# Expert weights of a mixture of experts: gate and up loaded in whole rows, each load behind two splits

## The chip, the cores and the metric

The kernel runs as one program on one core of a Trainium2 chip. The metric is device time in microseconds (us) of one execution, from the first to the last instruction and what lies around them. Five engines work side by side, each on its own list of instructions: TensorE (PE in the profile; its weight loads are PEld), VectorE (DVE), ScalarE (ACT), GpSimd (POOL) and SyncE (SP), which here only issues transfers. Semaphores order them. Transfers are carried by 16 DMA engines that all queues share.

## The reference, cut to what matters

One decoder layer on 2048 tokens of width 1024, float32. A token mixer comes first (projection, pooling, windowed attention, output projection); then a mixture of 32 experts, each token going to two of them. The change touches only the experts:

```python
def run_block(args):            # one block of 128 tokens, all of one expert e
    tok, e = args
    xb = h[tok]
    a = xb @ w_gate[e]          # 128 x 1024 by 1024 x 512
    u = xb @ w_up[e]
    return (jax.nn.silu(a) * u) @ w_down[e]   # 128 x 512 by 512 x 1024
```

An expert has as many blocks as its tokens need, and each block's rows, times the tokens' shares, are added to the tokens' sums.

## The kernel before

The experts' stage walks a list of blocks. For these inputs there are 47 blocks for 32 experts; most experts have one block, the others two or more. Matrices are multiplied in three passes of split numbers: every weight part is split into a rounded high part (`cut_high` on ACT, L1718) and the remainder (`cut_low` on DVE, L1724), and PE takes hi by hi, hi by lo and lo by hi.

**Parts.** An expert's weights lie in 12 parts. Parts 0 to 7 hold gate and up together: part `g = 4 * half + kp` has 256 of the 1024 rows (`kp`) and 256 of the 512 columns (`half`). Parts 8 to 11 are 128 rows each of the down matrix, 1024 columns wide. The unsplit numbers are in `raw_gu` and `raw_d`, one copy of each; the split ones in `hi_gu`, `lo_gu`, `hi_d`, `lo_d`, also one copy of each.

**Loads.** SP brings one expert ahead (`load`, L1729): for each part in turn it waits until the part's `cut_low` is done (`lo_ready`), so that the raw buffer is free, and issues the part's transfers: two of 256 KB for parts 0 to 7 (gate and up, L1441), one of 512 KB for parts 8 to 11 (L1444). A row of a gate or up transfer is 256 columns, 1 KB, in DRAM. The first expert's loads are issued in the stage before (`route`).

**A block.** In the last block of an expert, ACT and DVE also split the next expert's parts, each part as soon as PE has used the old one (`used`). ACT's order is written out by hand: SiLU of half 0, parts 0 and 1, the transposed hidden half 0, part 2, SiLU of half 1, the first half of the next block's tokens, hidden half 1, part 3, the second half of the tokens, parts 4 to 11, and last `ys`, the block's output times its shares (L1912). DVE follows in the same order. ACT and DVE wait in order: a part that has not landed (`part_loaded`) holds everything behind it. PE multiplies half 0, half 1, turns hidden halves and the next tokens in between, and ends with the down matrix.

**GpSimd.** It gathers the tokens of the block after next (L1774), issued when PE has turned the second half of the next block's tokens, and adds `ys` to the sum in DRAM by an indirect transfer that reads and writes (L1778, the scatter), issued when `ys` is done. Both go over the same 16 DMA engines (queue q0; SP's loads are q1).

Below, "a splitting block" is a block in which the next expert's parts are split, and "a run" is a series of splitting blocks one right after the other. Blocks are counted from 0.

Of the kernel before, what the change touches and what calls it, by code (L numbers as in the profile page):

```python
# [5 lines left out]
P = 128  # L6
D = 1024
# [14 lines left out]
DE = 512  # L22
KE = DE // P
# [15 lines left out]
ds = bass.ds  # L39
# [1393 lines left out]
                take_logits(LAST)  # L1433


def load_part(eng, g, e, raw_gu, raw_d, w_gate, w_up, w_down, loaded):

    if g < GU:
        half, kp = divmod(g, 4)
        for m, w in enumerate((w_gate, w_up)):  # L1440
            eng.dma_start(raw_gu[:, g, m, :, :], w[0, ds(e, 1), ds(kp * 2 * P, 2 * P), ds(half * H2, H2)]  # L1441
                          .rearrange("e (k p) f -> p (e k) f", p=P)).then_inc(loaded, 16)
    else:
        eng.dma_start(raw_d[:, g - GU, :], w_down[0, ds(e, 1), ds((g - GU) * P, P), :].rearrange("e p f -> p (e f)")  # L1444
                      ).then_inc(loaded, 16)

H2 = DE // 2  # L1450
GU, PARTS = 8, 12


def x1_part(t, raw_gu, raw_d):
    return raw_gu[:, t, :, :, :].rearrange("p m k f -> p (m k f)") if t < GU else raw_d[:, t - GU, :]


def route(nc, logits, choice, ident, table, slot_rows, slot_place, slot_share, raw_gu, raw_d, w_gate, w_up, w_down):
# [10 lines left out]
    with ExitStack() as ctx:  # L1469
        s = Scope(nc, ctx, "route")  # L1470
# [9 lines left out]
        gmax, top, pick, both, prefix = (choice[n] for n in ("gmax", "top", "pick", "both", "prefix"))  # L1480
# [23 lines left out]
        with nc.Block() as block:  # L1504
# [44 lines left out]

            @block.sync  # L1550
            def _(sp):
                for g in range(PARTS):
                    load_part(sp, g, 0, raw_gu, raw_d, w_gate, w_up, w_down, first_loaded)
                sp.wait_ge(first_loaded, 16 * (2 * GU + KE))

            @block.scalar
            def _(act):
# [85 lines left out]
def experts(nc, table, slot_rows, slot_place, slot_share, ident, h_dram, raw_gu, raw_d, w_gate, w_up, w_down, y_sum, x1_dram,  # L1643
# [7 lines left out]
    with ExitStack() as ctx:  # L1651
        s = Scope(nc, ctx, "moe")
# [12 lines left out]
        p_turn = s.ps("p_turn", [P, 2, 512])  # L1665
        p_gu = s.ps("p_gu", [P, 2, 2, 512])
        p_y = s.ps("p_y", [P, 2, 512])
        part_loaded = [s.sem(f"part_loaded{g}") for g in range(PARTS)]
        hi_ready = [s.sem(f"hi_ready{g}") for g in range(PARTS)]
        lo_ready = [s.sem(f"lo_ready{g}") for g in range(PARTS)]  # L1670
        used = [s.sem(f"used{g}") for g in range(PARTS)]
# [30 lines left out]
            return count  # L1702

        def raw_part(g):
            return raw_gu[:, g, :, :, :] if g < GU else raw_d[:, g - GU, :]

        def hi_part(g):
            return hi_gu[:, g, :, :, :] if g < GU else hi_d[:, g - GU, :]
# [3 lines left out]

        def cut_high(act, g, n, b):

            act.wait_ge(part_loaded[g], (32 if g < GU else 16) * n)
            if b is not None:
                act.wait_ge(used[g], b + 1)
            nc.scalar.activation(hi_part(g), raw_part(g), ACT.Copy).then_inc(hi_ready[g], 1)  # L1718
# [7 lines left out]
        with nc.Block() as block:  # L1726
            @block.sync
            def _(sp):
                def load(e, before):  # L1729

                    for g in range(PARTS):
                        sp.wait_ge(lo_ready[g], before)
                        load_part(sp, g, e, raw_gu, raw_d, w_gate, w_up, w_down, part_loaded[g])

                for g in range(PARTS):
                    sp.sem_inc(part_loaded[g], 32 if g < GU else 16)  # L1736

                def reload(b):
                    with sp.If(entry(sp, 1, b, 1) > 0):
                        load(entry(sp, 0, b, NE - 1), entry(sp, 2, b, NE))  # L1740

                sp.dma_start(mod[:, :], gate_dram.partition_broadcast(P)).then_inc(mod_loaded, 16)
                count = by_blocks(sp, reload)

                cut = entry(sp, 2, NB, NE) + 1
                for g in range(PARTS):
                    sp.wait_ge(lo_ready[g], cut)
                    sp.dma_start(x1_part(g, raw_gu, raw_d), x1_dram[ds(g * P, P), :]).then_inc(x1_loaded, 16)

                def load_y(t):  # L1750
                    sp.dma_start(y_tile(t), y_sum[ds(t * P, P), :]).then_inc(y_loaded[t % RING], 16)

                sp.wait_ge(added, 16 * count + 16)
                for t in range(RING):
                    load_y(t)
                for t in range(TILES):
                    sp.wait_ge(summed, t + 1)
                    sp.dma_start(out[0, ds(t * P, P), :], y_tile(t)).then_inc(y_stored[t % RING], 16)
                    if t < TILES - PARTS:
                        sp.dma_start(x1_part(t, raw_gu, raw_d), x1_dram[ds((PARTS + t) * P, P), :]).then_inc(late_loaded[t], 16)  # L1760
                    if 1 <= t and t - 1 + RING < TILES:
                        sp.wait_ge(y_stored[(t - 1) % RING], 16 * ((t - 1) // RING + 1))
                        load_y(t - 1 + RING)
                for i in range(RING):
                    sp.wait_ge(y_stored[i], 16 * len(range(i, TILES, RING)))
# [239 lines left out]
def build(nc, x, c, w_ada, b_ada, g_pre_mix, g_post_mix, g_pre_ffn, g_post_ffn, w_in, w_pool_group, pool_scale,  # L2005
# [14 lines left out]
    with ExitStack() as ctx:  # L2020
        def top(name, shape, dt=F32, side="left"):
            return ctx.enter_context(nc.sbuf_tensor(name, shape, dt, side=side))

        ident = top("ident", [P, P])
        constants(nc, ident)
        ahead = ExitStack()
        first_qk = ahead.enter_context(nc.sbuf_tensor("first_qk", [P, 2, SEQ], F32, side="right"))
        with ExitStack() as mixer:
            h_hi = mixer.enter_context(nc.sbuf_tensor("h_hi", [P, KD, SEQ], F32R))
            h_lo = mixer.enter_context(nc.sbuf_tensor("h_lo", [P, KD, SEQ], F32R))  # L2030
            project(nc, x, c, g_pre_mix, ident, w_in, w_ada, h_hi, h_lo, proj, b_ada, (g_post_mix, g_pre_ffn, g_post_ffn), mod_dram, y_sum, w_branch_pool,
                    w_branch_att, w_out, branch_cut, out_cut, first_qk)
        table, slot_rows = top("table", [1, 4, NB + 1], I32), top("slot_rows", [P, NB + 2], I32)
        slot_place, slot_share = top("slot_place", [P, NB], I32), top("slot_share", [P, NB])
        logits = top("logits", [P, TILES, NR])
        with ExitStack() as mixed:
            def mid(name, shape, dt=F32):
                return mixed.enter_context(nc.sbuf_tensor(name, shape, dt))

            wb_hi, wb_lo = mid("wb_hi", [P, KP_MIX, D], F32R), mid("wb_lo", [P, KP_MIX, D], F32R)  # L2040
            wg, scale = mid("wg", [P, POOL_TILES, P]), mid("pool_scale", [P, POOL_TILES])
            pooled = mid("pooled", [P, POOL_TILES, 512])
            wr, rbias = mid("wr", [P, KD, NR]), mid("rbias", [P, NR])
            attend(nc, proj, ident, att, branch_cut, w_pool_group, pool_scale, wb_hi, wb_lo, wg, scale, pooled,
                   w_group_router, w_expert_router, b_group_router, b_expert_router, wr, rbias, first_qk)
            ahead.close()
            with ExitStack() as late:
                def right(name, shape):
                    return late.enter_context(nc.sbuf_tensor(name, shape, F32R, side="right"))

                y = late.enter_context(nc.psum_tensor("y", [P, 2, D], F32))
                wo_hi, wo_lo = right("wo_hi", [P, EARLY_K, D]), right("wo_lo", [P, EARLY_K, D])
                z_hi, z_lo = right("z_hi", [P, 2, POOL_TILES, 512]), right("z_lo", [P, 2, POOL_TILES, 512])
                merge(nc, proj, att, ident, wb_hi, wb_lo, wg, scale, pooled, z_hi, z_lo, out_cut, wo_hi, wo_lo, merged, y)
                choice = {n: mid(f"choice_{n}", shape)[tuple(slice(None) for _ in shape)] for n, shape in (
                    ("iota_e", [P, NE]), ("gmax", [P, TILES]), ("gtmp", [P, TILES, EG]), ("sel", [P, TILES]), ("el", [P, BATCH, NE]),
                    ("etmp", [P, BATCH, NE]), ("top", [P, 2, TILES]), ("pick", [P, 2, TILES, NE]), ("both", [P, TILES, NE]),
                    ("prefix", [P, TILES + 1, NE]))}
                mix_out(nc, x, merged, pooled, z_hi, z_lo, wo_hi, wo_lo, wb_hi, wb_lo, y, mod_dram, ident, wr, rbias, x1_dram, h_dram,
                        logits, choice)  # L2060
            raw_gu, raw_d = top("raw_gu", [P, GU, 2, 2, H2], side="right"), top("raw_d", [P, KE, D], side="right")
            route(nc, logits, choice, ident, table, slot_rows, slot_place, slot_share, raw_gu, raw_d, w_exp_gate, w_exp_up, w_exp_down)
        experts(nc, table, slot_rows, slot_place, slot_share, ident, h_dram, raw_gu, raw_d, w_exp_gate, w_exp_up, w_exp_down,
                y_sum, x1_dram, mod_dram[0:1, ds(3 * D, D)], out)

# [22 lines left out]
```

## Time and profile before

| what | value |
|---|---|
| median of 3 runs | 2554.03 us (2549.22 to 2555.63) |
| the profiled execution | 2548.85 us, its span 2547.1 us |
| the experts' blocks in it | about 1590 to 2485 us |
| PE busy over the span | 2334.5 us (92%) |
| DVE, ACT busy over the span | 1328.0 us (52%), 995.8 us (39%) |
| median from issue to landing, gate / up / down loads | 6.2 / 7.3 / 9.9 us |

The profile is of one execution, on the hardware. Times in its rows are us from the start of the span; busy time is the union of an engine's instructions, and modelled ends of matmuls make a busy PE no proof that PE is at its peak.

### The profile page before, as it was taken

The page shows a single profiled execution, that of the slowest core. Times are in us where ns is not written, and L with a number is a line of the kernel's source. Part 1 is how long each engine was busy: PE and PEld are TensorE (multiplying, and loading weights), DVE is VectorE, ACT ScalarE, POOL GpSimd, SP SyncE. Part 2 cuts the span into 40 slices and gives each one's busy share as a digit, 9 for nine tenths or more (in the row PEclk, how much of TensorE's full clock was granted, in tenths as well). Part 3 has the DMA queues.
Part 4 walks back from the last instruction along what each step waited for, and adds up shares of the span by engine and source line. Part 5 has one row for each costly group of instructions (what it writes and reads, how often), then busy time and mean ns, then how long its engine had stood idle before and what let it go on. Part 6 is the DMA issues. An engine that isn't in the chain of part 4 may idle for free. (4 is left out here: it accounts for less than half of the span.)

```text
span 2547.1 us, 39499 instructions
## 1 busy us (share of the span) xinstructions
PE 2334.5 (92%) x13361; PEld 1994.7 (78%) x13362; DVE 1328.0 (52%) x1763; ACT 995.8 (39%) x1642; POOL 480.1 (19%) x376
## 2 busy tenths in 40 slices
PE   3999999999999989989979995998999999999990
PEld 2788888877888867877758884888999999999990
DVE  6763232222111118877734446886766284656746
ACT  4300000000101006665513222786867385656743
POOL 0011111101212221100015442121212121212110
PEclk9999999999999998999989996999999999999995
DMA  7123423312447455448865434999999598888968
GB/s 264 50 74 141 148 99 115 132 50 88 160 147 248 165 189 173 164 132 265 269 202 178 145 111 143 334 354 355 299 312 296 144 331 267 256 245 256 291 208 313
DMA packets 312713, 516.61 MB, mean 203 GB/s; under 512 B 23469, under 2 KB 228805, under 8 KB 303304
## 3 DMA queue, kind: packets, MB, share of 16 engines
q1 hardware_dynamic: 281978, 418.81, 48.3%
q0 software_dynamic: 18000, 65.54, 10.0%
q10 hardware_dynamic: 12672, 31.46, 3.2%
q8 instruction: 34, 0.56, 0.1%
q14 instruction: 29, 0.24, 0.0%
HBM read 385.50 MB, written 130.24 MB: 202 GB/s over the span
## 5 line engine op out<-in xcount | busy, mean ns | idle before, releaser
L330 PE MATMUL proj_psum<-h_hi,proj_w_hi 128*128 128x512 f32 x1216 | 484.8, 399 | 10.7 <-DVE h_lo L432 9.7
L331 PE MATMUL proj_psum<-h_lo,proj_w_hi 128*128 128x512 f32 x1216 | 482.5, 397 | 0.0
L332 PE MATMUL proj_psum<-h_hi,proj_w_lo 128*128 128x512 f32 x1216 | 482.4, 397 | 0.0
L490 DVE COPY proj_out<-proj_psum 128x512 f32<-128x512 f32 x152 | 123.1, 814 | 599.3 <-PE proj_psum L332 598.3
L1818 PE MATMUL moe_p_gu<-moe_hi_gu,moe_xT_hi 128*128 128x256 f32 x1504 | 427.1, 284 | 1.5 <-DVE moe_xT_lo L1944 1.5
L1819 PE MATMUL moe_p_gu<-moe_lo_gu,moe_xT_hi 128*128 128x256 f32 x1504 | 422.8, 281 | 0.0
L1820 PE MATMUL moe_p_gu<-moe_hi_gu,moe_xT_lo 128*128 128x256 f32 x1504 | 422.8, 281 | 0.0
L1724 DVE TENSOR_TENSOR moe_lo_gu<-raw_gu,moe_hi_gu 128x1024 fp32r<-128x1024 f32 x256 | 302.8, 1223 | 45.6 <-ACT moe_hi_gu L1718 45.6
L1818 PEld LDWEIGHTS moe_p_gu<-moe_hi_gu,moe_xT_hi 128*128 128x128 f32 x1504 | 284.7, 189 | 3.8 <-issue 1.9
L1819 PEld LDWEIGHTS moe_p_gu<-moe_lo_gu,moe_xT_hi 128*128 128x128 f32 x1504 | 285.0, 190 | 2.1
L1820 PEld LDWEIGHTS moe_p_gu<-moe_hi_gu,moe_xT_lo 128*128 128x128 f32 x1504 | 284.8, 189 | 0.0
L330 PEld LDWEIGHTS proj_psum<-h_hi,proj_w_hi 128*128 128x128 f32 x1216 | 229.7, 189 | 66.7 <-issue 12.2
L270 ACT ACTIVATE proj_w_hi<-proj_raw 128x1024 fp32r<-128x1024 f32 x38 | 40.3, 1061 | 597.5 <-PE proj_psum L332 544.9
L332 PEld LDWEIGHTS proj_psum<-h_hi,proj_w_lo 128*128 128x128 f32 x1216 | 229.5, 189 | 55.6
L331 PEld LDWEIGHTS proj_psum<-h_lo,proj_w_hi 128*128 128x128 f32 x1216 | 229.8, 189 | 54.5
L1718 ACT ACTIVATE moe_hi_gu<-raw_gu 128x1024 fp32r<-128x1024 f32 x256 | 255.8, 1051 | 8.9 <-SPq L1736 8.9
L316 POOL TENSOR_TENSOR proj_w_lo<-proj_raw,proj_w_hi 128x1024 fp32r<-128x1024 f32 x38 | 108.7, 2862 | 625.0 <-ACT proj_w_hi L270 625.0
L1818 PE MATMUL moe_p_y<-moe_hi_d,moe_hT_hi 128*128 128x512 f32 x376 | 160.7, 427 | 0.0
L1724 DVE TENSOR_TENSOR moe_lo_d<-raw_d,moe_hi_d 128x1024 fp32r<-128x1024 f32 x128 | 148.2, 1212 | 2.6 <-ACT moe_hi_d L1718 2.6
L1820 PE MATMUL moe_p_y<-moe_hi_d,moe_hT_lo 128*128 128x512 f32 x376 | 149.2, 397 | 0.0
L1819 PE MATMUL moe_p_y<-moe_lo_d,moe_hT_hi 128*128 128x512 f32 x376 | 148.5, 395 | 0.0
L1778 POOL DMA_INDIRECT y_sum<-moe_ys,moe_place x47 | 92.8, 1974 | 270.0 <-ACT moe_ys L1912 270.0
(301 smaller groups left out, 3581.4 us busy)
## 6 DMA issues: line engine op xcount, KB each, us to landing
raw_gu<-in_w_exp_gate SPq DMA_DIRECT2D x256, 256.0 KB, 6.2
raw_gu<-in_w_exp_up SPq DMA_DIRECT2D x256, 256.0 KB, 7.3
raw_d<-in_w_exp_down SPq DMA_DIRECT2D x128, 512.0 KB, 9.9
projected<-proj_out SPq DMA_DIRECT2D x38, 1024.0 KB, 4.2
proj_raw<-in_w_in SPq DMA_DIRECT2D x38, 512.0 KB, 10.8
proj_w_rest<-in_w_ada SPq DMA_DIRECT2D x8, 2048.0 KB, 9.7
y_sum<-proj_w_rest SPq DMA_DIRECT2D x20, 512.0 KB, 9.4
out_cut<-proj_cut ACTq DMA_DIRECT2D x32, 256.0 KB, 3.0
```

The costliest lines, as they stand in the source:

```text
L270: nc.scalar.activation(w_hi[:, u, :, :], raw[:, u, :, :], ACT.Copy).then_inc(hi_ready[u], 1)
L316: pool.tensor_tensor(w_lo[:, u, :, :], raw[:, u, :, :], w_hi[:, u, :, :], ALU.subtract).then_inc(lo_ready[u], 1)
L330: pe.matmul(bank, w_hi[:, u, k, :], h_hi[:, k, tok], start=(k == 0), stop=False)
L331: pe.matmul(bank, w_hi[:, u, k, :], h_lo[:, k, tok], start=False, stop=False)
L332: return pe.matmul(bank, w_lo[:, u, k, :], h_hi[:, k, tok], start=False, stop=(k == KD - 1))
L490: ins = dve.tensor_copy(view[:, ds(tg * per, per), :], psum[:, u, tg, :].rearrange("p (m r) -> p m r", r=dilation))
L1718: nc.scalar.activation(hi_part(g), raw_part(g), ACT.Copy).then_inc(hi_ready[g], 1)
L1724: dve.tensor_tensor(lo_part(g), raw_part(g), hi_part(g), ALU.subtract).then_inc(lo_ready[g], 1)
L1778: pool.indirect_dma_start(out=y_sum, out_offset=bass.IndirectOffsetOnAxis(ap=rows[:, 0:1], axis=0), in_=ys[:, :], in_offset=None, compute_ ...
L1818: pe.matmul(bank, x_hi, w_hi, start=first, stop=False)
L1819: pe.matmul(bank, x_hi, w_lo, start=False, stop=False)
L1820: return pe.matmul(bank, x_lo, w_hi, start=False, stop=last)
```

## The change

Gate and up are loaded in four pairs of transfers instead of eight: load `l` brings all 512 columns of 256 rows, so that a row is 2 KB and a transfer 512 KB. Since load `l` fills the raw buffers of parts `l` and `l + 4`, it is issued when both have been split; its place among SP's loads is still ahead of the down parts. Parts, splits and their order on ACT, DVE and PE are as before; a split of gate and up now reads its 1024 numbers of a partition in four pieces of 1 KB with steps between them. `raw_gu` has another shape and the same size. At the end of the kernel `raw_gu` and `raw_d` are used once more, for tiles of the residual stream (`x1_part`); their waits follow the new shape.

```diff
-def load_part(eng, g, e, raw_gu, raw_d, w_gate, w_up, w_down, loaded):
-    if g < GU:
-        half, kp = divmod(g, 4)
+def load_part(eng, l, e, raw_gu, raw_d, w_gate, w_up, w_down, loaded):
+    if l < KP_GU:
         for m, w in enumerate((w_gate, w_up)):
-            eng.dma_start(raw_gu[:, g, m, :, :], w[0, ds(e, 1), ds(kp * 2 * P, 2 * P), ds(half * H2, H2)]
+            eng.dma_start(raw_gu[:, l, m, :, :], w[0, ds(e, 1), ds(l * 2 * P, 2 * P), :]
                           .rearrange("e (k p) f -> p (e k) f", p=P)).then_inc(loaded, 16)
...
+def load_of(g):
+    return g % KP_GU if g < GU else g - GU + KP_GU
+
+def parts_of(l):
+    return (l, l + KP_GU) if l < KP_GU else (l - KP_GU + GU,)
+
+KP_GU, LOADS = 4, 8
...
 def x1_part(t, raw_gu, raw_d):
-    return raw_gu[:, t, :, :, :].rearrange("p m k f -> p (m k f)") if t < GU else raw_d[:, t - GU, :]
+    return raw_gu[:, t // 2, t % 2, :, :].rearrange("p k f -> p (k f)") if t < GU else raw_d[:, t - GU, :]
+
+def x1_freed_by(t):
+    return parts_of(t // 2) if t < GU else (t,)
...
-            return raw_gu[:, g, :, :, :] if g < GU else raw_d[:, g - GU, :]
+            return raw_gu[:, g % KP_GU, :, :, ds(g // KP_GU * H2, H2)] if g < GU else raw_d[:, g - GU, :]
...
-            act.wait_ge(part_loaded[g], (32 if g < GU else 16) * n)
+            act.wait_ge(part_loaded[load_of(g)], (32 if g < GU else 16) * n)
...
-                    for g in range(PARTS):
-                        sp.wait_ge(lo_ready[g], before)
-                        load_part(sp, g, e, raw_gu, raw_d, w_gate, w_up, w_down, part_loaded[g])
+                    for l in range(LOADS):
+                        for g in parts_of(l):
+                            sp.wait_ge(lo_ready[g], before)
+                        load_part(sp, l, e, raw_gu, raw_d, w_gate, w_up, w_down, part_loaded[l])
...
-                for g in range(PARTS):
-                    sp.wait_ge(lo_ready[g], cut)
-                    sp.dma_start(x1_part(g, raw_gu, raw_d), x1_dram[ds(g * P, P), :]).then_inc(x1_loaded, 16)
+                for t in range(PARTS):
+                    for g in x1_freed_by(t):
+                        sp.wait_ge(lo_ready[g], cut)
+                    sp.dma_start(x1_part(t, raw_gu, raw_d), x1_dram[ds(t * P, P), :]).then_inc(x1_loaded, 16)
...
-            raw_gu, raw_d = top("raw_gu", [P, GU, 2, 2, H2], side="right"), top("raw_d", [P, KE, D], side="right")
+            raw_gu, raw_d = top("raw_gu", [P, KP_GU, 2, 2, DE], side="right"), top("raw_d", [P, KE, D], side="right")
```

## Rows read from the trace of the kernel before

**Rows 1.** Busy time by stretch: us, engines busy (x), PEclk, DMA share, GB/s.

```profile
1626.10:1767.20 141.10, 132.20 (x943) 121.42 (x942) 118.44 (x128) 115.12 (x141) 27.05 (x28) 1.00 1.07 353
1767.20:2485.10 717.90, 711.58 (x5086) 658.43 (x5085) 436.64 (x511) 457.80 (x589) 145.32 (x156) 1.00 0.85 265
```

**Rows 2.** ACT's timeline, the output of blocks 0, 1, 6 and 7: start us, us.

```profile
1626.09 1.10 ACT L1912 ACTIVATE moe_ys<-moe_p_y,slot_share 128x1024 f32<-128x1024 f32 x1
...
1644.85 1.10 ACT L1912 ACTIVATE moe_ys<-moe_p_y,slot_share 128x1024 f32<-128x1024 f32 x1
...
1746.45 1.09 ACT L1912 ACTIVATE moe_ys<-moe_p_y,slot_share 128x1024 f32<-128x1024 f32 x1
...
1767.23 1.10 ACT L1912 ACTIVATE moe_ys<-moe_p_y,slot_share 128x1024 f32<-128x1024 f32 x1
```

**Rows 3.** Waits from 1560 to 2500 us: us in total, times, longest.

```profile
PEld moe_p_turn L1810 <- DVE moe_hid L1964: 22.2, 32, 2.4
...
ACT moe_hi_d L1718 <- DMA raw_d<-in_w_exp_down: 8.7, 10, 1.5
...
SPq L1504 <- PEq L1504: 12.4, 1, 12.4
```

**Rows 4.** Three short stretches, columns as in rows 1.

```profile
1148.00:1156.00 8.00, 7.81 (x36) 6.05 (x36) 6.91 (x15) 4.03 (x7) 0.00 (x0) 1.00 1.05 387
1707.00:1711.00 4.00, 2.76 (x23) 2.76 (x24) 2.72 (x4) 3.84 (x6) 1.45 (x1) 1.00 1.09 348
1718.00:1720.50 2.50, 2.50 (x22) 2.45 (x21) 2.50 (x3) 2.50 (x4) 0.50 (x2) 1.00 1.02 409
```

**Rows 5.** Packets and queues of DMA, 1148 to 1156 us.

```profile
DMA packets 1697, 3.10 MB, mean 387 GB/s; under 512 B 189, under 2 KB 189, under 8 KB 1696
```

**Rows 6.** ACT's timeline in block 11, from the output of block 10 on.

```profile
1824.33 1.10 ACT L1912 ACTIVATE moe_ys<-moe_p_y,slot_share 128x1024 f32<-128x1024 f32 x1
...
1827.02 2.00 ACT L1718 ACTIVATE moe_hi_gu<-raw_gu 128x1024 fp32r<-128x1024 f32 x2
...
1829.17 1.06 ACT L1718 ACTIVATE moe_hi_gu<-raw_gu 128x1024 fp32r<-128x1024 f32 x1
1830.92 0.38 ACT L1895 ACTIVATE moe_act_g<-moe_p_gu 128x256 f32<-128x256 f32 x1 [0.69 <-PE moe_p_gu L1820]
...
1833.45 1.05 ACT L1718 ACTIVATE moe_hi_gu<-raw_gu 128x1024 fp32r<-128x1024 f32 x1
1835.00 0.60 ACT L1875 ACTIVATE moe_xT_hi<-moe_p_turn 128x512 fp32r<-128x512 f32 x1 [0.50 <-PE moe_p_turn L1810]
1835.50 3.89 ACT L1718 ACTIVATE moe_hi_gu<-raw_gu 128x1024 fp32r<-128x1024 f32 x4
```

**Rows 7.** DVE's timeline: low splits before block 0 and, parts 4 to 7, in block 10.

```profile
1598.97 6.90 DVE L1724 TENSOR_TENSOR moe_lo_gu<-raw_gu,moe_hi_gu 128x1024 fp32r<-128x1024 f32 x6 [0.25 <-ACT moe_hi_gu L1718]
...
1817.83 4.67 DVE L1724 TENSOR_TENSOR moe_lo_gu<-raw_gu,moe_hi_gu 128x1024 fp32r<-128x1024 f32 x4 [0.23 <-ACT moe_hi_gu L1718]
```

**Rows 8.** SP's loads from 1786 to 1798 us (block 9, the queue empty before): issue to landing.

```profile
DMA to landing us min/median/max: 3.1/3.6/5.0
```

**Rows 9.** POOL's timeline: gather of block 10, scatter after it.

```profile
1817.83 1.00 POOL L1774 DMA_INDIRECT moe_xg<-h_moe,moe_row  x1 [0.79 <-DMA y_sum<-moe_ys,moe_place]
...
1826.24 2.28 POOL L1778 DMA_INDIRECT y_sum<-moe_ys,moe_place  x1 [7.11 <-ACT moe_ys L1912]
```

**Rows 10.** DMA queues, 1824.9 to 1832 us, then 1832 to 1836 us: packets, MB, share.

```profile
q1 hardware_dynamic: 2327, 2.53, 109.3%
...
q0 software_dynamic: 143, 0.52, 65.7%
q1 hardware_dynamic: 167, 0.61, 40.0%
```

**Rows 11.** DMA queues, 1840.8 to 1843 us (a gather among gate and up loads).

```profile
q0 software_dynamic: 141, 0.52, 62.4%
```

**Rows 12.** SP's timeline: the first load of expert 1.

```profile
1594.92 0.41 SPq L1441 DMA_DIRECT2D raw_gu<-in_w_exp_gate  x1
```

More of the change, by code:

```diff
@@ L1433, in _ @@
                 take_logits(LAST)
-def load_part(eng, g, e, raw_gu, raw_d, w_gate, w_up, w_down, loaded):
-    if g < GU:
-        half, kp = divmod(g, 4)
+def load_part(eng, l, e, raw_gu, raw_d, w_gate, w_up, w_down, loaded):
+    if l < KP_GU:
         for m, w in enumerate((w_gate, w_up)):
-            eng.dma_start(raw_gu[:, g, m, :, :], w[0, ds(e, 1), ds(kp * 2 * P, 2 * P), ds(half * H2, H2)]
+            eng.dma_start(raw_gu[:, l, m, :, :], w[0, ds(e, 1), ds(l * 2 * P, 2 * P), :]
                           .rearrange("e (k p) f -> p (e k) f", p=P)).then_inc(loaded, 16)
     else:
-        eng.dma_start(raw_d[:, g - GU, :], w_down[0, ds(e, 1), ds((g - GU) * P, P), :].rearrange("e p f -> p (e f)")
+        eng.dma_start(raw_d[:, l - KP_GU, :], w_down[0, ds(e, 1), ds((l - KP_GU) * P, P), :].rearrange("e p f -> p (e f)")
                       ).then_inc(loaded, 16)
+def load_of(g):
+    return g % KP_GU if g < GU else g - GU + KP_GU
+def parts_of(l):
+    return (l, l + KP_GU) if l < KP_GU else (l - KP_GU + GU,)
 H2 = DE // 2
 GU, PARTS = 8, 12
+KP_GU, LOADS = 4, 8
 def x1_part(t, raw_gu, raw_d):
-    return raw_gu[:, t, :, :, :].rearrange("p m k f -> p (m k f)") if t < GU else raw_d[:, t - GU, :]
+    return raw_gu[:, t // 2, t % 2, :, :].rearrange("p k f -> p (k f)") if t < GU else raw_d[:, t - GU, :]
+def x1_freed_by(t):
+    return parts_of(t // 2) if t < GU else (t,)
 def route(nc, logits, choice, ident, table, slot_rows, slot_place, slot_share, raw_gu, raw_d, w_gate, w_up, w_down):
@@ L1551, in _ @@
             def _(sp):
-                for g in range(PARTS):
-                    load_part(sp, g, 0, raw_gu, raw_d, w_gate, w_up, w_down, first_loaded)
-                sp.wait_ge(first_loaded, 16 * (2 * GU + KE))
+                for l in range(LOADS):
+                    load_part(sp, l, 0, raw_gu, raw_d, w_gate, w_up, w_down, first_loaded)
+                sp.wait_ge(first_loaded, 16 * (2 * KP_GU + KE))
             @block.scalar
@@ L1667, in experts @@
         p_y = s.ps("p_y", [P, 2, 512])
-        part_loaded = [s.sem(f"part_loaded{g}") for g in range(PARTS)]
+        part_loaded = [s.sem(f"part_loaded{l}") for l in range(LOADS)]
         hi_ready = [s.sem(f"hi_ready{g}") for g in range(PARTS)]
@@ L1729, in load @@
                 def load(e, before):
-                    for g in range(PARTS):
-                        sp.wait_ge(lo_ready[g], before)
-                        load_part(sp, g, e, raw_gu, raw_d, w_gate, w_up, w_down, part_loaded[g])
-                for g in range(PARTS):
-                    sp.sem_inc(part_loaded[g], 32 if g < GU else 16)
+                    for l in range(LOADS):
+                        for g in parts_of(l):
+                            sp.wait_ge(lo_ready[g], before)
+                        load_part(sp, l, e, raw_gu, raw_d, w_gate, w_up, w_down, part_loaded[l])
+                for l in range(LOADS):
+                    sp.sem_inc(part_loaded[l], 32 if l < KP_GU else 16)
                 def reload(b):
@@ L1745, in _ @@
                 cut = entry(sp, 2, NB, NE) + 1
-                for g in range(PARTS):
-                    sp.wait_ge(lo_ready[g], cut)
-                    sp.dma_start(x1_part(g, raw_gu, raw_d), x1_dram[ds(g * P, P), :]).then_inc(x1_loaded, 16)
+                for t in range(PARTS):
+                    for g in x1_freed_by(t):
+                        sp.wait_ge(lo_ready[g], cut)
+                    sp.dma_start(x1_part(t, raw_gu, raw_d), x1_dram[ds(t * P, P), :]).then_inc(x1_loaded, 16)
                 def load_y(t):
```

## The prediction

> **What bounds the kernel now.** I read the busy time by stretch first. From block 1 to block 7 PE is busy 132 of 141 us and the DMA engines are covered all the time, at 353 GB/s; from there to the last block PE is busy 712 of 718 us and the DMA share is 0.85 [rows 1]. So there are two regimes. ACT's timeline separates them: the output of block 1 follows that of block 0 after 1644.85 - 1626.09 = 18.76 us, that of block 7 follows that of block 6 after 1767.23 - 1746.45 = 20.78 us [rows 2]. I take 18.76 us as the period that compute sets in a run: blocks 11, 24 and 25 have it too. The longer one is the transfers' own: in the table of waits ACT waits for down parts to land, 8.7 us in 10 waits [rows 3]. From block 1 to 7 the seven periods take 1767.23 - 1626.09 = 141.14 us, against 7 x 18.76 = 131.32 [rows 2]: 9.8 us are lost to transfers. That is what a faster load could win here, 0.4% of the execution. The other side is how little room compute has: PE waits for the hidden half that ACT's SiLU starts, 22.2 us in 32 waits [rows 3], so ACT, DVE and PE run in one ring, and whatever holds ACT holds PE.
>
> **What is removed.** An expert's gate and up are 2 x 1024 x 512 x 4 bytes = 4.19 MB, its down matrix 2.10 MB. In stretches with one kind of packet the rate was 348 GB/s for 1 KB rows and 409 for the 4 KB rows of the down parts; a stretch of another stage, whose data packets are nearly all of 2 KB, gave 387 [rows 4, 5]. I take 387: gate and up then need 10.84 us and not 12.05, 1.21 us less an expert; the bounds are the two neighbours, 0 at 348 and 1.79 us at 409. The period of a run that transfers alone set falls to 20.78 - 1.21 = 19.57 us, still over 18.76. The eight fewer issues an expert cost about 0.4 us each on SP [rows 12] and bound nothing, as SP has no other work in a block.
>
> The Trainium skill, "DMA: Bandwidth & Descriptors", section Bandwidth, gives about 358 GB/s as the limit of HBM for one core. By it gate and up would still need 11.7 us and the change would win 0.3 us an expert; the trace disagrees, with 387 and 409 GB/s, and the sum goes by the trace.
>
> **What is moved.** Before, part 0's buffer was reloaded as soon as part 0 was split. Now load 0 waits for part 4, load 3 for part 7, and the down loads queue behind them on SP. Call c the moment when part 4's low split ends: in block 10 it is 1817.83 + 4.67 / 4 = 1819.0 [rows 7]. From c, the next block's high splits start at +8.0 (part 0), +9.0, +10.2 (part 2) and +14.4 (part 3), from 1827.02, 1828.0, 1829.17 and 1833.45 [rows 6]. Behind part 2 ACT had 0.69 us to spare before the next SiLU, behind part 3 it had 0.50 us [rows 6]. So load 3 may land until +14.9, load 2 until +10.9. Parts 4 to 11 come later and are freer.
>
> When do they land? The first load into an empty queue landed 3.1 us after its issue [rows 8], of which 256 KB at 348 GB/s are 0.75: 2.3 us of lead. A load of 1.05 MB takes 10.84 / 4 = 2.71 us. Landings: 0.1 + 2.3 + 2.7 = +5.1, +7.8, +10.5, +13.2. All four are in time, load 2 barely, if nothing else uses the engines. Two transfers do. The gather is issued at c - 1.2 (1817.83), and its 0.52 MB move among the loads [rows 9, 11]; if the engines keep their full rate, it pushes them back by 0.52 / 0.387 = 1.3 us. With busy queues its bytes came from 1840.8 us on, some 4 us after its issue (block 11), among the first loads; with quiet queues I expect them before the first load's bytes. The scatter is issued at 1826.24, c + 7.2; no byte of it moved before 1832, then 0.52 MB did until 1836, while the loads got 0.61 MB: it starts at c + 13.0 and costs 4.0 - 0.61 / 0.409 = 2.5 us [rows 9, 10]. Those loads were of 4 KB rows. For 2 KB rows the bounds are 4.0 us, if loads get nothing beside it, and 0.52 / 0.387 = 1.3, if the engines kept their full rate; I keep the measured 2.5.
>
> So load 3, due to land at +13.2, is just through when the scatter begins; with the gather ahead of it, it would be through at +14.5, the scatter catches its end, and it lands at 13.2 + 1.3 + 2.5 = +17.0, 2.1 us too late. That lateness goes ACT, SiLU, PE, one for one, as the waits for down parts did before.
>
> The Trainium skill, the same page, section Rules for kernel authors, says to issue a DMA early, do the compute, and wait late. This change does the opposite with gate and up.
>
> **The sum.** The runs are blocks 0-7, 9-12, 14-15, 17-18, 22-25, 31-32, 38-39 and 41-42, counted from ACT's splits: 18 splitting blocks follow one right before them. For the two-block experts between, the loads have a whole block more, and cost nothing. In the seven blocks that follow the first of a run after a quiet queue (10, 15, 18, 23, 32, 39, 42) the gather is through in time: 0 us (up to 0.8 if the scatter takes the full 2.5 us from load 3: 15.7 against 14.9). Block 1 comes after loads that now start late: expert 1's first load moves from 1594.9 [rows 12] to the split of expert 0's part 4, 1598.97 + 3 x 1.15 = 1602.4 [rows 7]; 18.3 us of loads end near 1620.7, just as the next begin: I take 0.5 us, between 0 and 2.1. The other ten blocks (2-7, 11, 12, 24, 25) lie between the transfers' 19.57 (0.8 us over) and 18.76 + 2.1 = 20.9. A block made late lets the queue drain and the next gather pass, so I take the middle, 20.25: 1.5 us each. 10 x 1.5 + 0.5 = 15.5 us lost, 9.8 lost before: +5.7 us. On the profiled execution's own 2548.85 us that is 2554.6. The median of the runs stands 5.2 us above it, so I predict **2560 us**; for this case alone 2552 to 2567 (ten blocks at 0.8 and none else, -1.8; ten at 2.1 and block 1 too, +13).
>
> Costed at nothing: the first expert's loads, as SP then waited 12.4 us at the end of that stage [rows 3]; the residual tiles, issued behind the last expert's splits, which all end in one block, and needed after the last block at 2485 [rows 1]; and the split's steps of 1 KB, which the trace doesn't show: 256 numbers in a row stay together, and DVE has about 1 us a block to spare, enough for 0.12 us more in each of eight splits. Beyond that each 0.1 us would add 0.8 us a block.
>
> **Rivals.** (a) *Faster: the scatter misses load 3.* If its bytes start after +14.5 and not at +13.0, no load is late and only the transfers bound. Expert 1's loads end at 1620.7, seven more experts at 19.57 at 1757.7, the last split 1.05 later: block 7's output at 1758.8 and not 1767.23, -8.4 us; some 0.3 us each in blocks 12 and 25: -7.8, or 2546 us. For it: the delay of 6 us from issue is read beside 1 KB rows, and may grow with longer packets. Against: with mixed rows it was much the same. (b) *Every block is late.* If the gather also hits the loads after a quiet queue, all 18 lose 2.1 us: 37.8 - 9.8 = +28, or 2582 us. For it: the margin there is 0.2 us. Against: gather and load 0 are 1.3 us apart at issue, and a load needs 2.3 us to start. (c) *The rows bring nothing.* With 12.05 us for gate and up, load 3 lands at +14.4, in the scatter's reach even after a quiet queue, at +16.9 (2.0 us late in seven blocks) and at +18.2 with the gather (3.3 us; middle with the transfers' own 2.0 is 2.7 in ten): 14 + 27 + 0.5 - 9.8 = +32, or 2586 us. Against: 387 GB/s. The page's 358 GB/s, above, would end near this one.
>
> **Chances.** Forecast 0.58, (a) 0.17, (b) 0.18, (c) 0.07. The median can tell about 0.3% (7.7 us) from no change. Of the forecast about a third lies beyond +7.7, none below -7.7; (a) lies on the edge, half each; (b) and (c) are slower. Faster 0.09, same 0.46, slower 0.45. The range goes from just under (a) to just over (b): 2545 to 2583.
>
> **What would show it.** Right: 20 DMA issues an expert become 12; gate and up move near 387 GB/s when alone; SP's wait before the first load of an expert ends with part 4; ACT's waits move from down parts to part 3 (and 2) of gate and up; block 7's output comes 0 to 6 us earlier than 1767.23, and blocks 11, 12, 24, 25 have periods of 19.5 to 21 us. Blocks without splits stay as they are. Wrong: ACT waits at part 0 or 1 (the loads start later than c + 2.4), the isolated blocks 15, 18, 32 lengthen by over 1 us (b), the splits grow in length, or the run 1 to 7 keeps 18.76 us (the rate is well above 387).

## The result, and the profile after

The changed kernel takes 2585.71 us (median of 4 runs, 2582.83 to 2590.64), the kernel before 2551.62 us on the same chip (4 runs, 2547.04 to 2555.63): a ratio of 1.0132, with a 95% interval of 1.0115 to 1.0149. It is 1.3% slower. The forecast was 2560 us, with a range up to 2583. The profiled execution took 2586.82 us, its span is 2585.1 us; the span before was 2547.1 us, so 38.0 us are to be found in the two traces; by the medians the change cost 34.1 us.

The stretches that answer to [rows 1], of the kernel after (us, engines busy, PEclk, DMA share, GB/s), with two short ones from block 3 to set beside [rows 4, 10]:

```profile
1626.70:1775.00 148.30, 133.26 (x939) 120.24 (x938) 115.99 (x127) 114.01 (x142) 29.25 (x28) 1.00 1.00 349
1775.00:2522.80 747.80, 713.50 (x5091) 656.69 (x5089) 437.84 (x513) 458.04 (x590) 146.03 (x156) 1.00 0.77 254
1672.50:1676.50 4.00, 3.17 (x26) 3.05 (x26) 3.49 (x5) 2.54 (x4) 1.92 (x1) 1.00 1.05 390
1678.00:1682.00 4.00, 3.36 (x18) 2.48 (x18) 2.29 (x4) 1.05 (x3) 0.19 (x1) 1.00 1.04 280
```

PE, DVE and ACT are busy for as long as before, to about 2%; both stretches are longer by idle time. Blocks 1 to 7 lost 7 us, but the rest, which is not bound by transfers and has a lower DMA share than before, lost 30 us. The loads by themselves do run faster: 390 GB/s.

ACT's timeline, the outputs of blocks 0, 1, 6, 7 and 46 of the kernel after (start us, us), answers to [rows 2]:

```profile
1626.74 1.10 ACT L1924 ACTIVATE moe_ys<-moe_p_y,slot_share 128x1024 f32<-128x1024 f32 x1
...
1648.95 1.10 ACT L1924 ACTIVATE moe_ys<-moe_p_y,slot_share 128x1024 f32<-128x1024 f32 x1
...
1753.98 1.09 ACT L1924 ACTIVATE moe_ys<-moe_p_y,slot_share 128x1024 f32<-128x1024 f32 x1
...
1774.97 1.11 ACT L1924 ACTIVATE moe_ys<-moe_p_y,slot_share 128x1024 f32<-128x1024 f32 x1
...
2522.79 1.11 ACT L1924 ACTIVATE moe_ys<-moe_p_y,slot_share 128x1024 f32<-128x1024 f32 x1 [2.31 <-PE moe_p_y L1832]
```

Block 1 takes 22.21 us and not 18.76, block 7 takes 20.99 and not 20.78. From the first output to the last it is 896.05 us; before it was 2485.11 - 1626.09 = 859.02. So 37.0 of the 38.0 us lie between these rows, that is in the blocks. The periods of all blocks, read from such rows, say which: blocks without splits, and the first of a run, stand within 0.1 us of before (with one exception, block 8, which is 1.5 us shorter than before). Over 18.76 us, the 18 blocks that follow a splitting block lose:

| blocks | forecast | before | after |
|---|---|---|---|
| block 1 | 0.5 us | 0.0 us | 3.5 us |
| the ten (2-7, 11, 12, 24, 25) | 15.0 us | 10.2 us | 23.3 us |
| the seven after a quiet queue (10, 15, 18, 23, 32, 39, 42) | 0 us | 0.0 us | 21.3 us |
| sum | 15.5 us | 10.2 us | 48.1 us |

The waits from 1560 to 2530 us, kernel after (us in total, times, longest), beside [rows 3]:

```profile
ACT moe_hi_gu L1728 <- DMA raw_gu<-in_w_exp_up: 70.0, 53, 1.9
PEld moe_p_turn L1822 <- DVE moe_hid L1976: 54.9, 51, 1.9
```

No wait for down parts is left. ACT waits 70.0 us for gate and up, in 53 waits, about three in each of the 18 blocks, and PE's wait for the hidden half, the next link of the ring, went from 22.2 to 54.9 us.

One of the seven, block 15, shows how. ACT's timeline from the output of block 14 to that of block 15, kernel after; the brackets give the idle time before an instruction and what ended it:

```profile
1912.49 1.10 ACT L1924 ACTIVATE moe_ys<-moe_p_y,slot_share 128x1024 f32<-128x1024 f32 x1
...
1915.19 1.05 ACT L1728 ACTIVATE moe_hi_gu<-raw_gu 128x1024 fp32r<-128x1024 f32 x1
1916.60 1.06 ACT L1728 ACTIVATE moe_hi_gu<-raw_gu 128x1024 fp32r<-128x1024 f32 x1 [0.36 <-DMA raw_gu<-in_w_exp_up]
...
1919.27 1.06 ACT L1728 ACTIVATE moe_hi_gu<-raw_gu 128x1024 fp32r<-128x1024 f32 x1 [1.34 <-DMA raw_gu<-in_w_exp_up]
...
1924.77 1.06 ACT L1728 ACTIVATE moe_hi_gu<-raw_gu 128x1024 fp32r<-128x1024 f32 x1 [1.94 <-DMA raw_gu<-in_w_exp_up]
...
1926.21 3.89 ACT L1728 ACTIVATE moe_hi_gu<-raw_gu 128x1024 fp32r<-128x1024 f32 x4
...
1933.79 1.09 ACT L1924 ACTIVATE moe_ys<-moe_p_y,slot_share 128x1024 f32<-128x1024 f32 x1
```

The block takes 1933.79 - 1912.49 = 21.30 us. Part 0 starts at once; parts 1, 2 and 3 each wait for their load. POOL's and DVE's timelines around it, kernel after (the low splits of parts 4 to 7 are the x4):

```profile
1906.00 1.00 POOL L1786 DMA_INDIRECT moe_xg<-h_moe,moe_row  x1 [0.79 <-POOL moe_row L1783]
...
1914.41 2.28 POOL L1790 DMA_INDIRECT y_sum<-moe_ys,moe_place  x1 [7.11 <-ACT moe_ys L1924]
...
1906.00 4.67 DVE L1734 TENSOR_TENSOR moe_lo_gu<-raw_gu,moe_hi_gu 128x1024 fp32r<-128x1024 f32 x4 [0.23 <-ACT moe_hi_gu L1728]
```

Here c is 1906.00 + 4.67 / 4 = 1907.2. The gather is issued 1.2 us ahead of c, and the queue had been empty. DMA from 1903 to 1910 us, kernel after: rate in 40 slices of 0.175 us, then the queues (packets, MB, share):

```profile
GB/s 0 0 0 0 0 0 0 0 0 0 0 0 0 0 0 0 0 0 0 0 0 0 0 0 0 0 94 140 70 117 94 187 304 398 398 398 410 386 398 410
...
q0 software_dynamic: 144, 0.52, 24.9%
q1 hardware_dynamic: 69, 0.14, 5.2%
```

No byte moves before about 1907.6. Then the gather's 0.52 MB do, and until 1910, c + 2.8, the loads get only 0.14 MB, all but one packet of it after 1909.5, c + 2.3. The gather's bytes come first, as the forecast expected, but the loads wait for them. The loads of the same block in e5_no_gather, the changed kernel without gathers (see below), show when the loads would have begun. Its DVE timeline, and its rate from 1904 to 1912 us in 40 slices of 0.2 us, with nothing but loads in it:

```profile
1902.69 4.63 DVE L1734 TENSOR_TENSOR moe_lo_gu<-raw_gu,moe_hi_gu 128x1024 fp32r<-128x1024 f32 x4 [0.23 <-ACT moe_hi_gu L1728]
...
GB/s 0 0 0 0 0 31 113 133 236 307 307 379 266 338 338 410 379 430 389 430 379 400 369 338 358 338 379 369 399 389 348 430 338 399 369 420 358 440 379 420
```

There c is 1902.69 + 4.63 / 4 = 1903.85, and the loads' bytes move from 1905.0 on, c + 1.2: the gather holds their start back by 1.1 us. The chain of work that ended last, from 1900 to 1935 us, kernel after, by line:

```profile
by line: DMA raw_gu<-in_w_exp_up 36.4%; issue 18.9%; DVE moe_lo_gu L1734 9.6%; SPq L1440 8.4%; ACT moe_hi_gu L1728 6.1%; DVE moe_lo_d L1734 4.8%; PE moe_p_turn L1822 3.2%; PE moe_p_y L1831 2.7%; PE moe_p_y L1830 2.7%; PE moe_p_y L1832 2.7%;
```

Loads of up hold 36% of the chain, while PE's own instructions hold little: in the changed kernel these blocks hang on a load's way from the low split to its landing.

### The profile page after: what moved, and what is told of

Same layout as the page of the kernel before. It is cut to its first block and busy times, and to the rows that moved or that the text cites. A ratio compares the mean times of both kernels' runs of the same rounds, so it can differ in the third digit from the quotient of the medians.

```text
span 2585.1 us, 38999 instructions
## 1 busy us (share of the span) xinstructions
PE 2338.2 (90%) x13361; PEld 1991.0 (77%) x13362; DVE 1326.3 (51%) x1763; ACT 995.0 (38%) x1642; POOL 483.3 (19%) x376
## 5 line engine op out<-in xcount | busy, mean ns | idle before, releaser
L1790 POOL DMA_INDIRECT y_sum<-moe_ys,moe_place x47 | 101.2, 2154 | 285.5 <-ACT moe_ys L1924 285.5
```

Of the source, the lines that this page charges most:

```text
L1790: pool.indirect_dma_start(out=y_sum, out_offset=bass.IndirectOffsetOnAxis(ap=rows[:, 0:1], axis=0), in_=ys[:, :], in_offset=None, compute_ ...
```

## The experiments

The first four were timed on one chip beside 28 runs of the kernel before, with a median of 2552.23 us. The last four ran once each, leave work out, and ran on a chip where a run of the kernel before took 2561.98 us; so they are compared by the time from the first block's output to the last one's, each within its own trace.

### e1_layout: the new buffer and the strided splits, with the old loads

```diff
-            eng.dma_start(raw_gu[:, l, m, :, :], w[0, ds(e, 1), ds(l * 2 * P, 2 * P), :]
+            eng.dma_start(raw_gu[:, kp, m, :, ds(half * H2, H2)], w[0, ds(e, 1), ds(kp * 2 * P, 2 * P), ds(half * H2, H2)]
...
-                        for g in parts_of(l):
-                            sp.wait_ge(lo_ready[g], before)
+                        sp.wait_ge(lo_ready[l], before)
...
```

> The buffer of the changed kernel and its splits in steps of 1 KB, but the loads of before: half rows of 1 KB, each part's load issued when that part has been split. Theory 'late issue' (what costs is that a load waits for the later of its two parts, and then meets gather and scatter): as before, 0 us within 0.3%, run of blocks 1 to 7 again near 20.8 us a block at its end. Rival 'the new reads' (splits that read in four pieces are slower on ACT or DVE): splits longer than 1.05 and 1.22 us, and a good part of the 34 us, +10 or more.

Measured: 2551.41 us, ratio 0.9994 (0.998 to 1.0008). The groups of the splits of gate and up in e1_layout (all of the execution; busy us, mean ns of one | idle before):

```profile
L1735 DVE TENSOR_TENSOR moe_lo_gu<-raw_gu,moe_hi_gu 128x1024 fp32r<-128x1024 f32 x256 | 302.8, 1223 | 45.6 <-ACT moe_hi_gu L1729 45.6
...
L1729 ACT ACTIVATE moe_hi_gu<-raw_gu 128x1024 fp32r<-128x1024 f32 x256 | 255.8, 1051 | 9.5 <-SPq L1747 9.5
```

The kernel before has the same 1223 and 1051 ns, and four low splits take 4.67 us in both [rows 7]. Steps of 1 KB cost nothing; the loss is in the loads.

### e2_late: the late loads, with rows of 1 KB

```diff
         for m, w in enumerate((w_gate, w_up)):
-            eng.dma_start(raw_gu[:, l, m, :, :], w[0, ds(e, 1), ds(l * 2 * P, 2 * P), :]
+            for half in range(2):
+                eng.dma_start(raw_gu[:, l, m, :, ds(half * H2, H2)], w[0, ds(e, 1), ds(l * 2 * P, 2 * P), ds(half * H2, H2)]
...
```

> The changed kernel with each 512 KB transfer of gate or up cut in two transfers of half rows (1 KB packets); issue as late as in the changed kernel. Theory 'late issue': at 348 instead of 387 GB/s the four loads take 12.05 us and not 10.84, so load 3 lands 1.2 us later in 18 blocks: 22 us more than the changed kernel, some 55 us more than before (45 to 65). Rival 'large transfers or long packets are what hurts' (they hold up gather and scatter, or land late): the packets of before are back, so it falls to within 10 us of before.

Measured: 2611.16 us, ratio 1.0234 (1.0211 to 1.0256), 59 us over before. Its waits from 1560 to 2560 us:

```profile
ACT moe_hi_gu L1729 <- DMA raw_gu<-in_w_exp_up: 92.1, 58, 2.4
```

So the change is a gain and a loss on top of each other: late issue costs 59 us with short rows, and whole rows give 2611.16 - 2585.71 = 25.5 us of it back (the two medians of before differ by 0.6 us). From the first block's output to the last one's, e2_late takes 2543.96 - 1627.16 = 916.80 us, 20.8 more than the changed kernel. This is also a second test of the prediction's sum: its rival (c), late loads whose rows bring nothing, was put at 2586. It came to 2611, 25 us more, and the forecast itself came out 26 us too low. That the two miss by the same amount is luck. Between them the prediction had priced the rows at 14 us in the seven blocks after a quiet queue and at 12 in the ten of the table; by the periods the seven lose 24.5 us in e2_late and the ten 40.5, so the rows were worth 3.2 and 17.2.

### e3_order and e4_order_before: whole rows, issued earlier

```diff
+ORDER = (0, 1, 4, 5, 2, 6, 3, 7, 8, 9, 10, 11)
...
-                    cuts(range(2, 3))
+                    cuts((4,))
...
-                    cuts(range(3, 4))
+                    cuts((5,))
...
-                    cuts(range(4, PARTS))
+                    cuts((2, 6, 3, 7, *range(GU, PARTS)))
...
```

In e3_order the changed kernel splits parts 4 and 5 where it split 2 and 3, on ACT and DVE alike, so that both halves of loads 0 and 1 are done earlier; parts 2, 6, 3 and 7 are split behind them, so that loads 2 and 3 have longer to land. e4_order_before is the kernel before with this order of splits and loads.

> The changed kernel with another order of splits on ACT and DVE: parts 0, 1, 4, 5, 2, 6, 3, 7 (4 in the place of 2, 5 in the place of 3, then 2, 6, 3, 7 and the down parts). Load 0 is then issued some 6 us earlier in the block and load 1 some 3 us, loads 2 and 3 at about the same time, but parts 2, 3, 6 and 7 are also split last, so loads 2 and 3 have 8 us more to land. Theory 'late issue': no wait for gate and up is left; the transfers' own 19.57 us bound the run of blocks 1 to 7 alone: 6 to 9 us less than before, 40 us less than the changed kernel. Rival 'whole rows are what costs': within 10 us of the changed kernel.

> The kernel before (half rows) with the same order of splits, and its loads in that order. It tells whether the order alone is worth anything. Theory: the run of blocks 1 to 7 is bound by transfers at 20.78 us as before: 0 us within 0.3%. Rival (the order itself shortens the compute ring): as fast as the whole rows in that order, 6 to 9 us less than before.

Measured: e3_order 2542.42 us, ratio 0.9965 (0.995 to 0.998); e4_order_before 2551.57 us, ratio 0.9999 (0.9988 to 1.001). The run of blocks 1 to 7 in e3_order, by stretch, by its waits from 1560 to 2500 us, and ACT's outputs of blocks 6 and 7:

```profile
1625.02:1758.88 133.86, 130.38 (x926) 119.46 (x926) 116.84 (x127) 114.08 (x141) 29.73 (x28) 1.00 1.04 374
...
PEld moe_p_turn L1823 <- DVE moe_hid L1977: 12.4, 32, 0.9
...
ACT moe_hi_gu L1729 <- DMA raw_gu<-in_w_exp_up: 2.7, 3, 0.9
...
1739.31 1.10 ACT L1925 ACTIVATE moe_ys<-moe_p_y,slot_share 128x1024 f32<-128x1024 f32 x1
...
1758.88 1.11 ACT L1925 ACTIVATE moe_ys<-moe_p_y,slot_share 128x1024 f32<-128x1024 f32 x1
```

Blocks 1 to 4 are back at 18.75 to 18.78 us; blocks 5 to 7 take 19.60, 19.61 and 1758.88 - 1739.31 = 19.57 us, the period that the prediction had worked out for transfers alone. All 18 blocks lose 2.7 us, against 10.2 before. This is the version that beats both kernels: whole rows win what they promised once two of the loads are issued earlier and the other two are read later, and the order by itself wins nothing. Which of the two does more was not tried.

The Trainium skill, "DMA: Bandwidth & Descriptors", section Rules for kernel authors, says to issue a DMA early and to wait late. The runs agree, and give it a price here: with one and the same row length, 43 us lie between e3_order and the changed kernel.

### e5_no_gather to e8_before_alone: who meets the loads

e5_no_gather is the changed kernel without the gathers in the loop (every block works on tokens gathered at the start); e6_no_scatter leaves out the blocks' scatters (only the one ahead of the loop is issued); e7_alone leaves out both. e8_before_alone is the kernel before without both.

```diff
-                    gather(b + 2)
+                    gather(b + 2, False)
...
-                    pe.wait_ge(gathered, 16 * b + 16)
+                    pe.wait_ge(gathered, 16 if isinstance(b, int) else 32)
...
-                    add_to_sum(place)
...
```

> The changed kernel without the gathers of the blocks after the first two (the blocks then work on the tokens of block 1: left out are 47 transfers of 0.52 MB). Theory 'late issue, met by both': loads land 1.3 us or a little more earlier; load 1 and 2 are in time, load 3 at about +14 or, where the scatter still catches its end, at +16: the 18 blocks lose 0.5 to 1.5 us instead of 2.7: 15 to 35 us less than the changed kernel. Rival 'the gather is through in time after a quiet queue' (the prediction's step): the seven isolated blocks don't change.

> The changed kernel without the scatters of the blocks' outputs (left out: the sums, 47 transfers of 0.52 MB read and written). Theory: load 3 lands 2.5 to 3 us earlier, at +14 to +14.5 in time; loads 1 and 2 still meet the gather and are 1 to 2.5 us late: 18 blocks lose 0.5 to 1.5 us instead of 2.7: 15 to 35 us less than the changed kernel. If the losses by load 2 and load 3 don't add up but the later one decides, each of the two kernels alone gets back less than both together.

> The changed kernel without those gathers and without scatters. Theory: loads land at +5.1, +7.8, +10.5 and +13.2 after the split of part 4, all in time, and the transfers need 16 us a block: every block of a run takes 18.8 us: 48 us less than the changed kernel, 10 less than before. Rival 'the late issue is too late by itself': load 2 or 3 still holds ACT, periods of 19.5 us or more.

> The kernel before without those gathers and scatters, to set beside the last one. Theory: transfers need 17.1 us a block, under the 18.76 of compute: 10 us less than before, the same as the changed kernel without them within 0.3%.

Measured: 2575.49, 2572.43, 2559.27 and 2537.58 us. The last output of e5, e6, e7 and e8, in ACT's timelines (the first ones start at 1624.99, 1624.30, 1633.85 and 1627.98 us):

```profile
2512.36 1.11 ACT L1925 ACTIVATE moe_ys<-moe_p_y,slot_share 128x1024 f32<-128x1024 f32 x1 [2.31 <-PE moe_p_y L1833]
...
2508.68 1.11 ACT L1925 ACTIVATE moe_ys<-moe_p_y,slot_share 128x1024 f32<-128x1024 f32 x1 [2.31 <-PE moe_p_y L1833]
...
2496.17 1.11 ACT L1926 ACTIVATE moe_ys<-moe_p_y,slot_share 128x1024 f32<-128x1024 f32 x1 [2.31 <-PE moe_p_y L1834]
...
2475.76 1.11 ACT L1914 ACTIVATE moe_ys<-moe_p_y,slot_share 128x1024 f32<-128x1024 f32 x1 [2.31 <-PE moe_p_y L1822]
```

| kernel | first to last output | block 1 | the ten | the seven (each) |
|---|---|---|---|---|
| after | 896.05 us | 3.5 us | 23.3 us | 21.3 us (2.5 to 3.7) |
| e5, no gather | 887.37 us | 1.5 us | 25.5 us | 12.6 us (1.4 to 2.2) |
| e6, no scatter | 884.38 us | 2.2 us | 19.5 us | 15.3 us (1.9 to 2.5) |
| e7, neither | 862.32 us | 0.6 us | 10.1 us | 4.2 us (0.2 to 1.1) |
| before | 859.02 us | 0.0 us | 10.2 us | 0.0 us |
| e8, before with neither | 847.78 us | 0.0 us | 0.1 us | 0.0 us |

Gather and scatter together are worth 896.05 - 862.32 = 33.7 us, but the gather alone gives back 8.7 and the scatter alone 11.7: take one away, and the other still makes some load late; the two are not to be added. The gather hits after a quiet queue too: in block 15 of e6_no_scatter, with no scatter in the blocks, parts 1 and 2 wait for their loads, where in the same block of e7_alone only part 2 does, for 1.0 us (ACT's timeline of e6_no_scatter):

```profile
1910.08 1.06 ACT L1728 ACTIVATE moe_hi_gu<-raw_gu 128x1024 fp32r<-128x1024 f32 x1 [1.50 <-DMA raw_gu<-in_w_exp_up]
...
1912.78 1.06 ACT L1728 ACTIVATE moe_hi_gu<-raw_gu 128x1024 fp32r<-128x1024 f32 x1 [1.37 <-DMA raw_gu<-in_w_exp_up]
```

Even with nothing else on the engines the loads are late: e7 takes 862.32 - 847.78 = 14.5 us more than e8, where I had thought that they would be in time. A first stretch of loads in e7, block 1, then a later one, and part 2 in ACT's timeline of block 2:

```profile
1649.50:1653.50 4.00, 4.00 (x37) 4.00 (x36) 4.00 (x5) 4.00 (x5) 0.00 (x0) 1.00 0.96 337
1655.00:1659.00 4.00, 3.84 (x34) 3.63 (x33) 3.33 (x4) 3.12 (x5) 0.00 (x0) 1.00 1.05 399
...
1659.49 1.06 ACT L1728 ACTIVATE moe_hi_gu<-raw_gu 128x1024 fp32r<-128x1024 f32 x1 [1.36 <-DMA raw_gu<-in_w_exp_up]
```

The first loads out of an empty queue move at 337 GB/s in this stretch, the later ones at 399. But the slower start is not what makes load 1 late. The queue of e7_alone from 1649 us, just before its first byte, to 1655.63, which is c + 7.8 there (packets, MB, share):

```profile
q1 hardware_dynamic: 1149, 2.23, 95.0%
```

Loads 0 and 1 are 2.10 MB, so by the time at which the ledger had load 1 landed, as much had been moved; load 1 landed at +8.9. Every transfer leaves sixteen landing events in the trace and counts as landed with the last of them. Of this load's second transfer, fifteen had come by +8.2 and the sixteenth came at +8.9. Over the loads of 30 experts in e7_alone, half of the events of load 1's second transfer have come by +8.1 in the mean, near the ledger's +7.8, but the last one comes anywhere from +8.0 to +10.4. This lag costs the margin that load 2 had. The table sets the prediction's ledger (us from c to the landing of a load's second transfer) beside the trace, where each issue of SP has its landing; in block 15 of the kernel after, loads 1 to 3 can be checked on ACT's rows above, whose parts start 0.1 us after a landing: 1916.60, 1919.27 and 1924.77 are c + 9.4, + 12.1 and + 17.6.

| | load 0 | load 1 | load 2 | load 3 |
|---|---|---|---|---|
| needed by | +8.0 | +9.0 | +10.9 | +14.9 |
| forecast, alone | +5.1 | +7.8 | +10.5 | +13.2 |
| e7, block 2 | +5.3 | +8.9 | +11.6 | +14.3 |
| after, block 15 | +6.6 | +9.3 | +12.0 | +17.5 |
| after, block 3 | +6.2 | +8.9 | +11.6 | +16.8 |

Block 15 is among the mildest of its kind. Over the seven blocks after a quiet queue, loads 1 and 3 land at +10.0 and +18.0 in the mean in the changed kernel, at +8.8 and +14.2 in e7_alone. In the ten, loads 1 and 2 land at +9.1 and +11.8, in e7_alone at +9.2 and +11.9: there the gather costs these two loads nothing, and it is the scatter that makes load 3 late: +17.0 in the changed kernel and +17.2 in e5_no_gather, +14.6 in e7_alone.

## Why the prediction was wrong, step by step

**The step that failed** is "In the seven blocks that follow the first of a run after a quiet queue the gather is through in time: 0 us". They lost 21.3 us, 3.04 each: two thirds of the 32 us by which the sum (+5.7 us) missed the +37.9 of the table above. The step rested on one expectation that no row bore out, that with quiet queues the gather's bytes come before the first load's and cost it nothing. In block 15 they came first, but they moved where the loads' own would have: from c + 0.4 to about c + 2.8, while loads without a gather begin at c + 1.2. What was written against rival (b), that the gather is issued 1.3 us ahead and a load needs 2.3 us to start, measured the wrong thing. The 2.3 us are a landing less the transfer itself [rows 8]; in e5_no_gather the first byte came 0.9 us after the first issue (1904.13, then 1905.0), so less than half of the 2.3 us lies ahead of the bytes.

The gather was only half of it. Had it been through, the step would have failed still: e5_no_gather has no gather there, and the seven lose 12.6 us. That is the second error, in the ledger: "+5.1, +7.8, +10.5, +13.2". The first load was right to 0.2 us, but with nothing else on the engines loads 1 to 3 land 1.1 us later in block 2 of e7_alone. The rate of 2.71 us a load held from load 1 on, and by +7.8 the engines had moved what the ledger said; the step that was missing is the wait for the last of a load's sixteen shares. With load 2 due at +10.9 and load 3 reached by a scatter from +13.0 on, a ledger with margins of 0.4 and 0.2 us decided 0 against 3 us in each of 18 blocks. The ledger was there to be doubted: the first load's 3.1 us [rows 8] is the landing of one transfer, the rate that followed it was taken from another stage [rows 4], and no row showed when a series of loads lands.

**A term too small.** In the ten blocks I chose 1.5 us, the middle of 0.8 and 2.1, since a late block would let the queue drain and the next gather pass. The gather did pass, as the landings of loads 1 and 2 show, but the loads' own lag still put load 3 in the scatter's reach. They lost 2.33 us each: the lateness renews itself in every block. Block 1, put at 0.5 us, lost 3.5: its load 1 lands at +10.3, as in the blocks after a quiet queue.

**What held.** The rate for rows of 2 KB: 390 GB/s against 387, and a transfer-bound period of 19.57 us, where e3_order shows 19.57 to 19.61. The scatter's price: from 1678 to 1682 us 0.50 MB of it went beside 0.62 MB of loads, 4.0 - 0.62 / 0.39 = 2.4 us against 2.5, and load 3 in a run landed at +16.8 against +17.0. This last agreement is luck in part: the forecast has 1.3 us of gather in it, and in block 3 loads 1 and 2 land where they do in e7_alone without any gather, so that the loads' own lag stands in its place. Waits moved from the down parts to gate and up, issues fell from 20 to 12 an expert (128 transfers each of gate, up and down for 32 experts), and the splits kept their length (e1_layout). Of the things that were to show the forecast wrong, two came: ACT waits at part 1, and the isolated blocks are longer by over 1 us.

**The rivals.** (b), every block late, 2582 us at a chance of 0.18, comes nearest, at a higher price: 2.67 us a block and not 2.1. Its mechanism, the gather, is only a part of it, since the seven blocks lose 12.6 of their 21.3 us without it too. (a) fell: the scatter did catch load 3. (c) fell with the 390 GB/s. What stays open is why the last share of a load lags behind the others, and why the first 4 us of loads run at 337 GB/s; no run took that apart.

## What to carry to other kernels

A longer row buys rate, but if the larger transfer must wait for more of its buffer, the price is lateness, and it is paid in every block where the loads have to land just behind their issue: work out each load's landing against its first reader, with room for its last share and with every other transfer that can fall in between, before the gain in rate is counted. When margins in such a ledger are smaller than what its terms are known to, treat all of the blocks as late, or as on time, together, and give that case its chance; a middle value describes none of them. And ask whether the readers can be reordered: here the same loads behind another order of splits turned +1.3% into -0.35%.

## What the runs showed of the hardware

A gather of 0.52 MB into an empty queue moved its first bytes some 1.6 us after its issue (1906.00, then 1907.6), and until 1910 the transfers of another queue got 0.14 MB beside it; their first bytes came at c + 2.3, and at c + 1.2 where no gather was. Loads of 512 KB that begin from an empty queue moved at 337 GB/s in one stretch of 4 us, and at 390 to 399 GB/s some microseconds later. A transfer counts as landed with the last of its sixteen shares: with nothing else on the engines, the last event of load 1 came up to 1.3 us after the one before it (e7_alone). Two transfers that each delay a third are worth 8.7 and 11.7 us one by one, and 33.7 us together.
